# Attention scores from 128-row products with zero-padded queries instead of 64-row products on halves of the array

**Trace summary.** How to read it: one execution, slowest core, us unless ns; L and a number is a source line. 1 busy time by engine, 2 the same in 40 slices (tenths; PEclk the granted TensorE clock), 3 DMA queues, 4 the chain that set the end, 5 groups by cost and what they waited for, 6 DMA issues and landing times.

```text
span 2059.9 us, 47668 instructions; the slowest of 8 cores (2029.9 to 2059.9 us)
## 1 busy us (share of the span) xinstructions
PE 1656.2 (80%) x16774; PEld 838.8 (41%) x16774; DVE 1153.3 (56%) x2115; ACT 1451.7 (70%) x1727; POOL 360.4 (17%) x307
## 2 busy tenths in 40 slices
PE   1676757798777888899989989989989998977754
PEld 1555545455444444433434334334333443433221
DVE  2668765425557424457655366664446765447753
ACT  1778866677878887687888768887768887833310
POOL 2246555015534102100001100001110000010000
PEclk9787878698878877799999999999999999999888
DMA  9933430487787304522134522224432222444345
GB/s 210 224 124 127 153 108 12 102 128 113 145 166 184 112 12 157 163 63 68 58 93 127 161 83 63 63 61 131 154 119 57 73 58 86 122 166 140 93 110 191
DMA packets 134200, 235.84 MB, mean 114 GB/s; under 512 B 18576, under 2 KB 75696, under 8 KB 132948
## 3 DMA queue, kind: packets, MB, share of 16 engines
q1 hardware_dynamic: 113668, 186.08, 29.6%
q0 software_dynamic: 20304, 46.71, 12.0%
HBM read 236.41 MB, written 34.09 MB: 131 GB/s over the span
## 4 chain that ended last, share of the span: by engine, by line
PE 52%; DVE 18%; ACT 8%; issue 8%; DMA 7%; POOL 3%; SPq 2%; DVEq 1%; POOLq 0%; ACTq 0%
PE ps L1110 13%; PE ps L1097 13%; PE ps L1337 10%; PE ps L1353 5%; ACT arena L2088 4%; DMA arena<-w_ada_p 3%; DMA arena<-x_rot 3%; PE ps L1295 2%; DVE arena L1876 2%; DVE arena L1878 2%; PE ps L1056 1%; PE ps L1154 1%; ACT arena L1983 1%; POOL arena L702 1%; PE ps L989 1%
## 5 line engine op out<-in xcount | busy, mean ns | idle before, releaser
L2088 ACT ACTIVATE arena<-ps 128x1024 bf16<-128x1024 f32 x1024 | 1030.0, 1026 | 255.0 <-PE ps L1097 216.6
L1097 PE MATMUL ps<-arena 64*128 64x512 bf16 x2048 | 430.1, 415 | 66.4 <-ACT arena L2088 64.3
L1110 PE MATMUL ps<-arena 128*128 128x65 bf16 x8192 | 457.8, 202 | 21.8 <-DVE arena L1602 19.7
L1110 PEld LDWEIGHTS ps<-arena 128*128 128x128 bf16 x8192 | 329.2, 102 | 283.4 <-issue 282.9
L1337 PE MATMUL ps<-arena 128*128 128x512 bf16 x1408 | 383.8, 390 | 57.1 <-DVE arena L1878 42.6
L1097 PEld LDWEIGHTS ps<-arena 64*128 64x128 bf16 x2048 | 103.1, 94 | 390.6 <-issue 371.5
L1353 PE MATMUL ps<-arena 128*128 128x512 bf16 x704 | 192.0, 389 | 39.2 <-DMA arena<-wdn_s 30.2
L1337 PEld LDWEIGHTS ps<-arena 128*128 128x128 bf16 x1408 | 113.2, 100 | 157.2 <-issue 90.7
L934 POOL DMA_DIRECT2D x_s<-arena x17 | 9.8, 578 | 956.7 <-DVE arena L1812 956.7
L1876 DVE SCALAR_TENSOR_TENSOR arena<-ps,arena 128x511 f32<-128x511 f32 x176 | 131.9, 750 | 18.7 <-DVE arena L1874 0.5
L1878 DVE SCALAR_TENSOR_TENSOR arena<-ps,arena 128x510 f32<-128x510 f32 x176 | 131.8, 749 | 18.7 <-DVE arena L1876 0.5
(11 more groups left out here) (145 smaller groups left out, 1942.1 us busy)
## 6 DMA issues: line engine op xcount, KB each, us to landing
arena<-wup_s SPq DMA_DIRECT2D x220, 256.0 KB, 2.7
arena<-wdn_s SPq DMA_DIRECT2D x176, 256.0 KB, 3.3
arena<-x_rot SPq DMA_DIRECT2D x32, 1024.0 KB, 10.3
wup_s<-w_up_p POOLq DMA_DIRECT2D x4, 2816.0 KB, 28.4
arena<-w_dn_p SPq DMA_DIRECT2D x22, 512.0 KB, 4.7
arena<-w_ada_p POOLq DMA_DIRECT2D x8, 1024.0 KB, 12.5
arena<-x_rot SPq DMA_DIRECT2D x16, 512.0 KB
x_s<-arena POOLq DMA_DIRECT2D x16, 512.0 KB, 4.8
```

The source lines that it names most:

```text
L1097: mm = e.matmul(ps[:, 2 * (G % 2) + kv, :], lhsT=kT[hp, kt * 128:(kt + 1) * 128], rhs=qT[hp, qb, :], start=True, stop=True)
L1110: mm = e.matmul(ps[:, 4 + kv, j * 65:(j + 1) * 65], lhsT=P[G % NP][:, kv, j * 128:(j + 1) * 128], rhs=Vx[:, kt, kv, :], start=(kt == 0 and ...
L2088: e.activation(out=P[G % NP], in_=ps[:, 2 * (G % 2):2 * (G % 2) + 2, :], func=AF.Exp, scale=0.125).then_inc(S("exp_rdy"), 1)
```

**Starting point.**

| what | value |
|---|---|
| median of 3 runs | 2062.26 us (2061.88 to 2063.86) |
| profiled execution, span of its slowest core (core 5) | 2059.9 us |
| TensorE (PE) busy | 1656.2 us, 80% |
| ScalarE (ACT) busy | 1451.7 us, 70% |
| exponentials, L2088 | 1024 of 1026 ns, 1030.0 us busy |
| score products, L1097 | 2048 of 415 ns, 430.1 us busy |
| value products, L1110 | 8192 of 202 ns, 457.8 us busy |
| mean granted TensorE clock, core 5 | 0.891 |

**Task.**

```python
def gqa_attention(q, k, v):
    scale = HEAD_DIM ** -0.5
    qb = q.reshape(b, s // Q_BLOCK, Q_BLOCK, N_KV_HEADS, groups, HEAD_DIM)   # groups = 4
    def one_block(q_blk):
        scores = jnp.einsum('bqhgd,bkhd->bhgqk', q_blk, k) * scale
        probs = jax.nn.softmax(scores, axis=-1)
        return jnp.einsum('bhgqk,bkhd->bqhgd', probs, v)
    out = lax.map(one_block, qb)
```

**Modification.** The score products take all 128 partitions of the key tile. Their queries come from two buffers `qz`, each holding for either head a 128x512 tile with that head's queries on its 64 partitions and zeros on the others. The buffers alternate by query block; ScalarE issues the two copies for block b+1 in item 8 of block b, and the first two blocks are filled during the projection stage. One of the buffers lies over the first two blocks of `qT`, the temporaries `tg` move to other space, and the exponential buffers go from four to three.

```diff
-NP = 4
+NP = 3
...
+        qz_a = AR.alloc([2, 512], BF16)
...
-        tg = [AR.alloc([512], F32) for _ in range(2)]
...
+        tg = [gbc[:, 0, 512:1024], gbc[:, 1, 0:512]]
+
+        qz = [qz_a, qT[:, 0:2, :]]
...
+                if p == 7:
+
+                    e.wait_ge(S("qz_zero"), 1)
+                    e.wait_ge(S("kt_ev"), QUNIT[(OWNPOS[0], 1)] + 1)
+                    for kv in range(2):
+                        hp = slice(64 * kv, 64 * kv + 64)
+                        e.dma_start(out=qz[0][hp, kv, :], in_=qT[hp, 0, :]).then_inc(S("qz_in0"), 16)
+                if p == 8:
+
+                    e.wait_ge(S("qz_in0"), 32)
+                    e.dma_start(out=qz[1][0:64, 0, :], in_=qT[0:64, 1, :]).then_inc(S("qz_in1"), 16)
...
             e.memset(Vx, 1.0).then_inc(S("vx_one"), 1)
+            e.wait_ge(S("vx_one"), 1)
+            e.memset(qz[0], 0.0).then_inc(S("qz_zero"), 1)
...
+                if p == 11:
+
+                    e.wait_ge(S("qz_in1"), 16)
+                    e.wait_ge(S("rp_add"), sum(1 for x_ in RPOS if x_ <= p))
+                    e.memset(qz[1][64:128, 0, :], 0.0).then_inc(S("qz_zero"), 1)
+                    e.wait_ge(S("qz_zero"), 2)
+                    e.memset(qz[1][0:64, 1, :], 0.0).then_inc(S("qz_zero"), 1)
...
             def qk(G):
                 qb, kt = divmod(G, NKT)
+                if kt == 0:
+                    e.wait_ge(S(f"qz_in{qb % 2}"), 32 * (qb // 2 + 1) - 16 * (qb % 2))
+                    if qb < 2:
+                        e.wait_ge(S("qz_zero"), 3)
                 if G >= 2:
                     e.wait_ge(S("exp_rdy"), G - 1)
                 for kv in range(2):
-                    hp = slice(64 * kv, 64 * kv + 64)
-                    mm = e.matmul(ps[:, 2 * (G % 2) + kv, :], lhsT=kT[hp, kt * 128:(kt + 1) * 128], rhs=qT[hp, qb, :], start=True, stop=True)
+                    mm = e.matmul(ps[:, 2 * (G % 2) + kv, :], lhsT=kT[:, kt * 128:(kt + 1) * 128], rhs=qz[qb % 2][:, kv, :], start=True, stop=True)
                 mm.then_inc(S("pe_qk"), 1)
...
+            def load_qz(b):
+
+                if b == 2:
+                    e.wait_ge(S("kt_ev"), NRU)
+                for kv in range(2):
+                    hp = slice(64 * kv, 64 * kv + 64)
+                    e.dma_start(out=qz[b % 2][hp, kv, :], in_=qT[hp, b, :]).then_inc(S(f"qz_in{b % 2}"), 16)
+
             def item(G):
...
+                if k == 8 and 1 <= qb < NQB - 1:
+                    load_qz(qb + 1)
```

**Forecast.** The prediction took TensorE and ScalarE together to bound the attention items, with TensorE setting the pace at the full clock. Its terms, 8 + 3 - 35 = -24 us, gave 2038 us, range 1992 to 2075.

**Effect.** The edit hardly moved the run time (-0.36%).

The changed kernel took 2057.62 us (median of 8 executions), the kernel before, run beside it, 2063.8 us: a ratio of 0.9964 with a 95% interval of 0.9948 to 0.998, about 7 us by the ratio.

A forecast was written before the change was run, and what follows sets the result against it.

The forecast's parts named there:

- A late item takes 1.12 us of TensorE instead of 1.11, +8 us in 768 items: Later 768 items: pair 0.43, value products 0.26, two fillers 0.43, both hand-over gaps gone; 0.01 us more each, +8 us.
- Three exponential buffers instead of four are free, the 28 copies of queries issued by ScalarE cost 3 us: Attention: pair already waits behind the value products that free its exponential buffer, so no cost; ScalarE's 28 copies +3 us.
- Half of the 274 us at 1.2 GHz come back at 2.4 GHz: Attention clock: longer pair keeps TensorE at work, so about half of 274 us rises; 137 us slow work become 68.
- Half of what the clock saves lies on the chain, -35 us: Attention: of 137 us of slow work becoming 68, about half the saving shortens the chain, -35 us.
- the sum: Whole kernel: 8 for later items, 3 for copies, -35 for the clock, together -24 us, so 2038 us.
- The way to slower: Attention: clock unchanged, some 174 items at 1.2 GHz pay 0.22 us more, +38 with the +11, 2111 us; slower 0.26.

**Why the prediction was half right.**

The prediction said 2038 us, 24 us faster; the kernel became about 7 us faster by its time (2057.62 against 2063.8) and about 5 by the mean span of its cores (2044.0 against 2049.1 on another chip). The range, 1992 to 2075, held it.

**Main cause.** Attention is 1024 items, each a pair of score products, one exponential on ScalarE and eight value products; TensorE fills in convolution work in the first 256 and other products in the later 768. 128-row score products keep TensorE at 2.4 GHz for 159 us more of that stage (250 us at 1.2 GHz before, 91 after), and items that won the full clock are where the time is gained. But each pair is longer, by 0.11 us for TensorE and by 0.20 us until ScalarE can go on, and that hands most of the gain back. By items in the two traces: those that won the full clock gained 33.4 us, those that lost it cost 7.9, and the longer pair cost 14.4 us at the full clock and 7.1 where the clock stayed low, in all some 4 us less. That the products do it was shown by putting the 64-row products back alone, with everything else kept: the later items returned from 1065 to 1073.7 us, the time at 1.2 GHz to 249 us and the mean span to within 0.4 us of the kernel before, and items at the full clock to within 1 ns (later) and 7 ns (first) of it. That a longer pair costs time at a high clock was shown by issuing the 64-row pair twice in the kernel before: with 79 us at 1.2 GHz, a pair of 0.54 us and the loss ahead of it kept, the later items took 113 us more than the changed kernel's.

- *A late item takes 1.12 us of TensorE instead of 1.11, +8 us in 768 items.* Right in its parts: the traces show 1.11 and 1.11 from pair to pair, the pair 0.11 longer, and the 0.10 us lost at the hand-over from 128-row products to the 64-row pair down to 0.01. That the later items at the full clock cost 7.0 us together is partly luck. The 340 a core that took 1.09 to 1.125 us before became 3 ns longer by the median, 1.8 us in all; some 6 us lie in the 98 that took less (1.5 us of such a difference is there with 64-row products back too). The Trainium skill, page TensorEngine Tiling (Array Packing), section Key Properties, says that a change of tiling mode drains TensorE; the trace agrees, with 0.53 us for two fillers ahead of a 64-row pair and 0.44 ahead of a 128-row one.
- *Three exponential buffers instead of four are free, the 28 copies of queries issued by ScalarE cost 3 us.* The copies cost less: with 64-row products back and the copies and three buffers kept, the later items took 1073.7 us against 1073.1.
- *Half of the 274 us at 1.2 GHz come back at 2.4 GHz.* Right in kind, and more than half: 159 of 250 us. Issuing the 64-row pair twice in the kernel before brought the low time down to 79 us as well, so longer work in each item is enough and full rows are not needed. The Trainium skill, page TensorE: Matmul & The Clock Gate, section What's actually happening, says that the clock is throttled by default and activity releases it; that run agrees, with 250 us falling to 79.
- *Half of what the clock saves lies on the chain, -35 us.* The step that failed, with the sum behind it. The 159 us are about 80 us of saved work, and the items that changed clock moved by 25.5 us net (-33.4 and +7.9): a third, not half, their own longer pair included. And the sum charged the longer pair only by TensorE's pace and only in the later items. Where ScalarE waits for the score pair, as it often does in the first 256 items, what counts is the time from the pair's start to the exponential, 0.747 us instead of 0.546. The hand-over gives back 0.10 of that where a filler product runs straight ahead of the pair. Where the pair starts only when the exponential two items back has ended, the exponentials now follow each other by up to 0.99 us (75 times a core by 0.985 to 0.996, 7 times before, 4 with 64-row products back). Items of the first 256 at the full clock became 45 ns longer, 7.4 us in all, and the 54 items that stay low, in both stages, cost 7.1 us more. Neither term was in the sum. With the terms as measured it is -25.5 + 14.4 + 7.1 = -4.0, near the 5 us of the mean spans.
- *What became of the first 256 items.* With 82 us less at 1.2 GHz they were no shorter: the items that won the clock gained 13.1 us, and the others lost 16.7. With the 128-row products in those items alone cores 4 to 7 had 46 us at 1.2 GHz there instead of 132 and took 377.3 us instead of 378.4; with them in the later items alone, the mean span was 5.8 us under the kernel before, against 5.1 with them in all items (another chip). So the net gain is made in the later items.
- *The way to slower, a clock that stays as it is and 0.22 us more for each slow item,* did not occur; the items that stayed low paid 0.10 to 0.15 us each.

Not settled: how much of the first items' balance is the longer pair and how much is waits for the convolution branch on other engines. Lengths there differ by up to 7 us between runs of equal products (377.3 to 384.0), as much as what is to be told apart.

**What to carry to other kernels.**

A product's price has two sides: the pace at which TensorE goes on (start to start) and the time until its result can be read. Replacing two overlapping half-array products by two full ones cost next to nothing by the first side (1.11 us from pair to pair either way), since the hand-over went away, and 0.20 us by the second; where another engine waits for the result, count the second. Price time at the low clock stage by stage, by what an item gains that wins the full clock (0.23 us here in the first items, 0.27 in the later ones), and charge the longer work to every item, at the full clock and in the items that stay slow.

**What the runs showed of the hardware.**

- A 64-row pair between 128-row products loses about 0.10 us on the way in (0.53 us instead of 0.44 for two fillers), and its 512 columns on either half took 0.32 us from the pair's start to the value products, where two 128-row products took 0.43: a gain of 1.34 times for the pair and none from item to item (1.11 us both).
- More TensorE work in each item raised its clock in every run that had it: 91 and 98 us of attention at 1.2 GHz with 128-row products, 79 with the 64-row pair issued twice, 250 with neither. Twice the pair was not paid back, though: the later items took 1178 us instead of 1073.
- Exponentials in a row start 0.90 to 0.92 us apart in the kernel before although each is listed with 1.03 us, so ScalarE alone would allow an item that pace. With the 128-row pair, after which the exponential starts 0.20 us later, 75 a core are 0.99 us apart, each with its pair started 0.14 us after the end of the exponential two before.
